# A decoder layer on eight Trainium2 cores: the halo's up projection as four groups of channels instead of two partial sums per side

## The chip, the cores and the metric

The kernel runs on the 8 cores of one Trainium2 chip. Each core computes 64 of the 512 tokens, alone, with no exchange between cores; all of them read the same weights from HBM. The metric is the device time of the slowest core in microseconds (us). A core has five engines that this text speaks of: PE (TensorE, matmuls; PEld are its weight loads), ACT (ScalarE), DVE (VectorE), POOL (GpSimd) and SP (SyncE, which here only issues DMAs).

## The reference, cut to what matters

One layer: an attention mixer, then a ConvGLU, each on an RMS-normed input and added to the residual, and a last RMSNorm. The change lies in the ConvGLU:

```python
D_MODEL, SEQ, D_FF, CONV_WIDTH = 1024, 512, 2816, 3
...
def conv_glu_mlp(h, w_up, conv_w, conv_b, w_down):
    T = h.shape[1]
    u = h @ w_up                                              # (T, 2 * D_FF)
    u_pad = jnp.pad(u, ((0, 0), (CONV_WIDTH - 1, 0), (0, 0)))
    w = conv_w.astype(u.dtype)
    u = sum(w[i] * u_pad[:, i:i + T] for i in range(CONV_WIDTH)) + conv_b.astype(u.dtype)
    a, g = jnp.split(u, 2, axis=-1)                           # the two sides
    return (jax.nn.silu(g) * a) @ w_down
```

All of it is float32. The convolution looks back two tokens. A core therefore needs `u` for its 64 own tokens and for the 2 tokens before them, which are called the halo.

## The kernel before

**Stages.** Keys, values and queries come first (to about 67 us of the profiled execution), then compression and scores (to 133 us), the attention output (to 163 us), the up projection (163 to 229 us), the down projection (to 249 us) and the last norm. PE takes its instructions in program order, and every wait is a semaphore written out by hand. Weights come as tiles of 128 x 1024 float32 (512 KB) over SP's queue into a ring of 24 slots; SP issues the load of a tile when PE has released the slot that it goes to (semaphore `whole`).

**Up projection.** The 2816 channels of each side are 22 blocks of 128, worked in six chunks: five of 4 blocks (512 channels of each side) and one of 2 blocks (256). For a chunk, each of the 8 slices `k` of 128 input channels has `2 * w` weight columns: first `w` of the value side, then `w` of the gate side. PE goes through a chunk twice:

1. Own tokens (L1162): the 64 tokens of slice `k` are the stationary operand, `w` weight columns stream past. The two sides go to the two halves of the PSUM partitions.
2. Halo (L1177): 32 tokens are stationary (2 of them are used, `HTOK = 32` is the width of a quarter of the array), and the same weights stream again. The output has four quarters of 32 PSUM partitions. Before the change a quarter holds one side's `w` channels, summed over the even or over the odd slices `k`: two partial sums for each side, which DVE adds later.

After a chunk ACT scales both results into SBUF (`u_tok` at L628, `uh_tok` at L629). In the middle of the next chunk's own tokens (after `k == 3`) PE runs `channels(c)`: it turns both results, block by block, from token rows into channel rows with 128 x 128 transposes, own tokens into bank `tr[0]` (L1145), halo into bank `tr[1]` (L1146). Then ACT copies the own tokens to `uT` (`channels_first`, L522 is its helper's line), DVE adds the halo's two partial sums into the first two columns of `uT` (`conv_halo`: a copy at L849, a wait for itself, an add at L851), POOL begins the convolution (L473) and DVE ends it (L862). The last chunk's `channels` runs inside the down projection, after its second tile. The down projection (L1187) uses one weight tile for each block of 128 channels.

`halo_tokens` (L922), used earlier in the kernel for the query and the output projection, already has four quarters of 256 different columns each.

Of the kernel before, what the change touches and what calls it, by code (L numbers as in the profile page):

```python
# [22 lines left out]
ALU = mybir.AluOpType  # L23
ACT = mybir.ActivationFunctionType
# [3 lines left out]
P = 128  # L28
T = 512
D = 1024  # L30
KT = D // P
# [23 lines left out]
HALO = TAPS - 1  # L55
# [24 lines left out]
CHUNK = 4  # L80
CHUNK_BLOCKS = [CHUNK] * (FT // CHUNK) + [FT % CHUNK]
CHUNKS = len(CHUNK_BLOCKS)
SIDES = 2
DH, DQ = D // 2, D // 4
HTOK = 32
# [18 lines left out]
def up_tile(c, k):  # L104


    w = CHUNK_BLOCKS[c] * P * SIDES
    return N_UP + sum(CHUNK_BLOCKS[:c]) * SIDES + k * w // D, k * w % D
# [28 lines left out]
def slot_of(n):  # L137

    first_late = N_W1 + RING
    if n < first_late:  # L140
        return n % RING, n - RING if n >= RING else None
    if n < first_late + LATE:
        return RING + n - first_late, None
    return slot_of(n - RING - LATE)[0], n - RING - LATE
# [20 lines left out]
def build(nc):  # L165
# [12 lines left out]
    with ExitStack() as ctx:  # L178
# [17 lines left out]
        def sem(name):  # L196
            return ctx.enter_context(nc.semaphore(name))
# [12 lines left out]
        u_factor = sb("u_factor", [P, 2])  # L210
# [17 lines left out]
        hT2h = at(off + 2 * size([P, KT, Q]), "hT2h", [P, KT, HTOK])  # L228
# [16 lines left out]
        def late_sb(name, shape, dt=F32):  # L245
            after[0] += size(shape)
            assert after[0] <= off + size([P, BRANCHES, TB, GROUPS, GQ])
            return at(after[0] - size(shape), name, shape, dt)

        aT = late_sb("aT", [P, FT, OWN])  # L250
        u_tok, uh_tok = late_sb("u_tok", [P, 2, CHUNK * P]), late_sb("uh_tok", [P, 2, CHUNK * P])
        uT = late_sb("uT", [P, 2, SIDES, CHUNK, Q])
        conv, th = late_sb("conv", [P, 2, SIDES, CHUNK, OWN]), late_sb("th", [P, 2, CHUNK, OWN])
        fgain = late_sb("fgain", [P, DH])
# [5 lines left out]
        slots = [sb(f"slot{s}", [P, D]) for s in range(RING)]  # L260
        slots += [at(late + s * D * 4, f"slot{RING + s}", [P, D]) for s in range(LATE)]

        bank = [ctx.enter_context(nc.psum_tensor(f"bank{n}", [P, 512], F32)) for n in range(8)]
        sc, tr = bank[4:6], bank[6:8]
# [11 lines left out]
        own_out, rows_made, rows_ready, uh_copied, uhT_done = sem("own_out"), sem("rows_made"), sem("rows_ready"), sem("uh_copied"), sem("uhT_done")  # L276
# [225 lines left out]
        def _(act):  # L502
            a = nc.scalar
# [68 lines left out]
            src = tr[1][:, 0:DQ].rearrange("p (k q t) -> p q k t", k=2, t=HTOK)  # L572
            for g in range(GROUPS):
                e = g // 2
# [4 lines left out]
            for h in range(2):  # L579
                r = slice(HD * h, HD * h + HD)  # L580
                c = 64 + GATES // 2 * h
# [38 lines left out]
            def u_copy(c):  # L620

                w = CHUNK_BLOCKS[c] * P
                wait_used(act, last_up_tile(c))
                if c == 0:
                    act.wait_ge(u_factor_done, 2)
                if c >= 2:
                    act.wait_ge(uT_ready, c - 1)
                a.activation(u_tok[:, c % 2, 0:w], bank[c % 2][:, 0:w], ACT.Identity, scale=u_factor[:, 0:1]).then_inc(u_copied, 1)  # L628
                a.activation(uh_tok[:, c % 2, 0:w], bank[2 + c % 2][:, 0:w], ACT.Identity, scale=u_factor[:, 1:2]).then_inc(uh_copied, 1)  # L629

            def gate_silu(c):
                act.wait_ge(conv_done, convs(c))
# [23 lines left out]
        def _(dve):  # L656
            v_ = nc.vector
# [41 lines left out]
            for g in range(GROUPS):  # L699
# [3 lines left out]
                for c in range(2):  # L703
                    r = slice(HD * c, HD * c + HD)
# [137 lines left out]
            def conv_halo(c):  # L842

                n = CHUNK_BLOCKS[c]
                dve.wait_ge(uT_ready, c + 1)
                src = tr[1][:, 0:n * P].rearrange("p (b e s t) -> p e s b t", b=n, e=2, s=SIDES)
                if c:
                    dve.wait_ge(conv_done, convs(c - 1))
                v_.tensor_copy(uT[:, c % 2, :, 0:n, 0:HALO], src[:, 0, :, :, 0:HALO]).then_inc(uhT_done, 1)  # L849
                dve.wait_ge(uhT_done, 2 * c + 1)  # L850
                v_.tensor_tensor(uT[:, c % 2, :, 0:n, 0:HALO], src[:, 1, :, :, 0:HALO], uT[:, c % 2, :, 0:n, 0:HALO], ALU.add).then_inc(uhT_done, 1)  # L851

            def conv_end(c):

# [33 lines left out]
        def _(pe):  # L888
            t_ = nc.tensor
# [39 lines left out]
            for g in range(GROUPS):  # L929
                project(N_KCVC + g, bank[g])  # L930
                if g == GROUPS - 2:
# [7 lines left out]
                    for q in range(4):  # L939
                        m = t_.matmul(sc[0][HTOK * q:HTOK * q + HTOK, TB + 1:TB + 2], sq[:, 0, Q0:Q0 + HTOK], ones[:, 0:1], start=True, stop=True)  # L940
# [12 lines left out]
            for k in range(KT):  # L953
                t_.matmul(sc[1][0:OWN, 0:GATES], hq[:, k, HALO:Q], wg[:, k, :], start=(k == 0), stop=(k == KT - 1))
                m = t_.matmul(sc[1][OWN:OWN + HTOK, 0:GATES], hq[:, k, 0:HTOK], wg[:, k, :], start=(k == 0), stop=(k == KT - 1))
# [4 lines left out]
            for k in range(4):  # L960
                m = t_.transpose(tr[0][:, k * P:(k + 1) * P], q_tok[:, k * P:(k + 1) * P], ident[:, :])
            m.then_inc(qT_ready, 1)
            for k in range(2):
                m = t_.transpose(tr[1][:, k * P:(k + 1) * P], qh_tok[:, k * P:(k + 1) * P], ident[:, :])  # L964
# [87 lines left out]
            for i in range(4):  # L1052
                s = parts(N_V + i)
                for t in range(TB):
# [3 lines left out]
                    for kk in range(2):  # L1058
                        k = 2 * i + kk
                        for h_, w_ in ((hT_h, wh), (hT_l, wh), (hT_h, wl)):  # L1060
                            m = t_.matmul(bank[t][:, :], h_[:, k, ts], w_[:, s, 512 * kk:512 * kk + 512],  # L1061
                                          start=(k == 0 and h_ is hT_h and w_ is wh), stop=(k == KT - 1 and w_ is wl))
# [15 lines left out]
            for c in range(2):  # L1078
# [3 lines left out]
                for m_ in range(CJ):  # L1082
                    n = N_W1 + 4 * c + m_ // 4
                    if m_ % 4 == 0:
                        wait_tile(pe, n)
                    for h in range(HH):
                        w = slots[slot_of(n)[0]][:, m_ % 4 * HID + h * P:m_ % 4 * HID + h * P + P]
                        m = t_.matmul(bank[2 * c + h][:, 0:P], w, blk[:, c, m_, :, :].rearrange("p g n -> p (g n)"), start=(m_ == 0), stop=(m_ == CJ - 1))  # L1088
# [13 lines left out]
            for h in range(PAIRS):  # L1102

                for b in range(BRANCHES):
                    for k in range(TB):
                        for g in (2 * h, 2 * h + 1):
                            t_.matmul(bank[h][half(g), 0:GQ], v[:, k, b * KV + g * HD:b * KV + g * HD + HD], pt[:, b, k, g, :],  # L1107
                                      start=(b == 0 and k == 0), stop=False)
                for g in (2 * h, 2 * h + 1):
                    m = t_.matmul(bank[h][half(g), 0:GQ], vc[:, g * HD:g * HD + HD], pc_T[:, g, :], start=False, stop=True)  # L1110
# [3 lines left out]
            for j in range(KT):  # L1114
# [3 lines left out]
                m = own_tokens(N_OUT + j, sc[0], oT[:, j, :], j == 0, j == KT - 1)  # L1118
            m.then_inc(own_out, 1)
            for j in range(KT):  # L1120
                halo_tokens(N_OUT + j, sc[1], oT[:, j, :], j == 0, j == KT - 1)
                if j == R - 1:
                    pe.wait_ge(x1_done, 1)
                    for k in range(4):
                        m = t_.transpose(tr[0][:, k * P:(k + 1) * P], x1[:, k * P:(k + 1) * P], ident[:, :])
# [9 lines left out]
            def channels(c):  # L1135

                pe.wait_ge(u_copied, c + 1)
                pe.wait_ge(uh_copied, c + 1)
                if c == 0:
                    pe.wait_ge(hT2_done, 2)  # L1140
                else:
                    pe.wait_ge(uT_done, c)
                    pe.wait_ge(uhT_done, 2 * c)
                for b in range(CHUNK_BLOCKS[c]):
                    t_.transpose(tr[0][:, b * P:(b + 1) * P], u_tok[:, c % 2, b * P:(b + 1) * P], ident[:, :])  # L1145
                    m = t_.transpose(tr[1][:, b * P:(b + 1) * P], uh_tok[:, c % 2, b * P:(b + 1) * P], ident[:, :])  # L1146
                m.then_inc(uT_ready, 1)

            for c in range(CHUNKS):
                w = CHUNK_BLOCKS[c] * P  # L1150
                if c >= 2:
                    pe.wait_ge(u_copied, c - 1)
                    pe.wait_ge(uh_copied, c - 1)
                elif c == 0:
                    pe.wait_ge(hT2_done, 1)
                def side(k, z):
                    n, col = up_tile(c, k)
                    return slots[slot_of(n)[0]][:, col + w * z:col + w * z + w]
                for k in range(KT):
                    wait_tile(pe, up_tile(c, k)[0])  # L1160
                    for z in range(SIDES):
                        t_.matmul(bank[c % 2][OWN * z:OWN * z + OWN, 0:w], hT2[:, k, :], side(k, z), start=(k == 0), stop=(k == KT - 1))  # L1162
                    if k == 3 and c == 0:
                        halo_channels()
                    elif k == 3:
                        channels(c - 1)
                    if k == 5 and c == 0:
                        pe.wait_ge(rows_made, 6)
                        pe.wait_ge(x1_squared, 2)
                        t_.matmul(sc[1][:, DQ:DQ + 1], halves[:, :], sumsq[:, TB + 2:TB + 3], start=True, stop=True)  # L1170
                        t_.matmul(sc[1][:, DQ + 1:DQ + 2], quarters[:, :], sumsq[:, TB + 3:TB + 4], start=True, stop=True).then_inc(rows_ready, 1)
                if c == 0:
                    pe.wait_ge(hT2_done, 2)
                for k in range(KT):
                    for z in range(SIDES):
                        r = HTOK * (SIDES * (k % 2) + z)
                        m = t_.matmul(bank[2 + c % 2][r:r + HTOK, 0:w], hT2h[:, k, :], side(k, z), start=(k < 2), stop=(k >= KT - 2))  # L1177
                    if k == KT - 1 or up_tile(c, k)[0] != up_tile(c, k + 1)[0]:
                        m.then_inc(whole, 1)
            for f in range(FT):  # L1180
# [5 lines left out]
                for h in range(2):  # L1186
                    m = t_.matmul(sc[0][OWN * h:OWN * h + OWN, :], aT[:, f, :], slots[slot_of(N_DOWN + f)[0]][:, 512 * h:512 * h + 512],  # L1187
                                  start=(f == 0), stop=(f == FT - 1))
# [103 lines left out]
```

## Time and profile before

| | us |
|---|---|
| median of 3 runs | 256.92 (255.82 to 257.19) |
| the profiled execution, its own time | 256.68 |
| span of its slowest core (core 2), first to last instruction | 254.8 |
| spans of the 8 cores | 251.0 to 254.8 |

The profiled execution's own time is 1.9 us more than its longest span; that part is start and end around the instructions. Rows of the profile and of the trace are those of core 2. PE's float32 matmuls appear as two records each; a transpose is one record.

### The profile page before, as it was taken

The page shows a single profiled execution, that of the slowest core. Times are in us where ns is not written, and L with a number is a line of the kernel's source. Part 1 is how long each engine was busy: PE and PEld are TensorE (multiplying, and loading weights), DVE is VectorE, ACT ScalarE, POOL GpSimd, SP SyncE. Part 2 cuts the span into 40 slices and gives each one's busy share as a digit, 9 for nine tenths or more (in the row PEclk, how much of TensorE's full clock was granted, in tenths as well). Part 3 has the DMA queues.
Part 4 walks back from the last instruction along what each step waited for, and adds up shares of the span by engine and source line. Part 5 has one row for each costly group of instructions (what it writes and reads, how often), then busy time and mean ns, then how long its engine had stood idle before and what let it go on. Part 6 is the DMA issues. An engine that isn't in the chain of part 4 may idle for free.

```text
span 254.8 us, 3714 instructions; the slowest of 8 cores (251.0 to 254.8 us)
## 1 busy us (share of the span) xinstructions
PE 239.4 (94%) x1477; PEld 141.5 (56%) x1477; DVE 98.4 (39%) x248; ACT 68.6 (27%) x131; POOL 57.0 (22%) x111
## 2 busy tenths in 40 slices
PE   8679999999999999997959999999999999999991
PEld 8458873678888887664749643432333323253330
DVE  3463619313543101465486310200436262558002
ACT  3459012183212113655323310101020303032001
POOL 3001060005950000226580000010505051452000
PEclk9889999979999999999997999999999999999998
DMA  7999970699834202999995000699999999999921
GB/s 172 269 306 316 319 290 3 148 303 319 285 97 149 87 0 74 259 313 325 331 330 185 0 3 0 177 272 349 314 313 366 321 334 334 305 310 329 347 101 41
DMA packets 16577, 57.93 MB, mean 227 GB/s; under 512 B 1840, under 2 KB 2480, under 8 KB 16560
## 3 DMA queue, kind: packets, MB, share of 16 engines
q1 hardware_dynamic: 15840, 56.50, 69.6%
q10 hardware_dynamic: 720, 1.20, 1.6%
q8 instruction: 12, 0.20, 0.3%
q14 instruction: 5, 0.04, 0.0%
HBM read 57.43 MB, written 0.26 MB: 226 GB/s over the span
## 4 chain that ended last, share of the span: by engine, by line
PE 59%; issue 20%; POOL 7%; DMA 5%; DVE 4%; ACT 2%; SPq 1%; POOLq 0%; DVEq 0%
PE bank L1061 9%; POOL conv L473 7%; PE bank L905 6%; PE bank L915 6%; PE bank L907 5%; PE bank L906 5%; DMA slot<-weights 5%; PE bank L1088 5%; PE bank L1162 4%; PE bank L990 3%; PE bank L1107 3%; PE bank L1015 3%; PE bank L922 3%; PE bank L1177 1%; SPq L372 1%
## 5 line engine op out<-in xcount | busy, mean ns | idle before, releaser
L1162 PE MATMUL bank<-slot,hT 128*64 128x512 f32 (+1 forms) x192 | 40.7, 563 | 0.0
L905 PE MATMUL bank<-hT_h,wh 128*128 128x512 f32 x64 | 26.8, 419 | 3.7 <-DVE hT_l L679 2.3
L473 POOL TENSOR_SCALAR conv<-uT,vec 128x64 f32<-128x64 f32 x44 | 18.6, 441 | 44.0 <-ACT uT L522 44.0
L907 PE MATMUL bank<-hT_l,wh 128*128 128x512 f32 x64 | 25.9, 405 | 0.0
L906 PE MATMUL bank<-hT_h,wl 128*128 128x512 f32 x64 | 25.9, 405 | 0.0
L1162 PEld LDWEIGHTS bank<-slot,hT 128*64 128x64 f32 x192 | 12.6, 136 | 23.1 <-issue 22.2
L515 ACT ACTIVATE wh<-slot 128x1024 fp32r<-128x1024 f32 x12 | 12.7, 1056 | 45.0 <-DMA slot<-weights 25.3
L862 DVE SCALAR_TENSOR_TENSOR conv<-uT,vec,conv 128x64 f32<-128x64 f32 x88 | 21.1, 282 | 8.8 <-POOL conv L473 3.7
L666 DVE TENSOR_TENSOR wl<-slot,wh 128x1024 fp32r<-128x1024 f32 x12 | 15.6, 1303 | 21.7 <-ACT wh L515 21.7
L738 DVE CUSTOM_DVE_ANT_0 prob<-bank,bias 128x512 f32<-128x512 f32 (+1 forms) x17 | 11.1, 688 | 26.6 <-PE bank L990 24.0
L1177 PE MATMUL bank<-slot,hT2h 128*32 128x512 f32 (+1 forms) x192 | 20.1, 560 | 0.0
L1187 PE MATMUL bank<-slot,aT 128*64 128x512 f32 x88 | 19.3, 594 | 0.0
L1088 PEld LDWEIGHTS bank<-blk,slot 128*128 128x128 f32 x128 | 15.2, 191 | 7.0 <-issue 6.9
L456 POOL TENSOR_TENSOR blk<-c,vec 128x256 f32<-128x256 f32 x16 | 13.4, 880 | 24.0 <-PE bank L964 24.0
L429 POOL TENSOR_TENSOR rstd_tok<-meansq,half_pow 128x6 f32<-128x6 f32 (+2 forms) x3 | 2.6, 873 | 65.9 <-DVE meansq L840 37.4
L1088 PE MATMUL bank<-blk,slot 128*128 128x128 f32 x128 | 17.0, 282 | 0.0
L905 PEld LDWEIGHTS bank<-hT_h,wh 128*128 128x128 f32 x64 | 12.6, 198 | 7.7 <-issue 2.1
L440 POOL TENSOR_SCALAR bias<-tab 128x512 f32<-128x512 f32 (+1 forms) x9 | 6.6, 740 | 40.7 <-DVE mn L738 40.7
L527 ACT ACTIVATE prob<-prob,mn 128x512 f32<-128x512 f32 (+1 forms) x17 | 12.1, 715 | 13.0 <-DVE mn L738 13.0
L628 ACT ACTIVATE u_tok<-bank,u_factor 128x512 f32<-128x512 f32 (+1 forms) x6 | 3.9, 652 | 40.5 <-PE bank L1177 40.5
L906 PEld LDWEIGHTS bank<-hT_h,wl 128*128 128x128 f32 x64 | 12.8, 200 | 2.5
L907 PEld LDWEIGHTS bank<-hT_l,wh 128*128 128x128 f32 x64 | 12.6, 197 | 2.8
(173 smaller groups left out, 314.5 us busy)
## 6 DMA issues: line engine op xcount, KB each, us to landing
slot<-weights SPq DMA_DIRECT2D x102, 512.0 KB, 12.6
xT_s<-xT SPq DMA_DIRECT2D x4, 512.0 KB, 9.7
tab<-positions ACTq DMA_DIRECT2D x1, 673.5 KB, 11.3
x<-x_own SPq DMA_DIRECT2D x1, 256.0 KB, 7.9
fgain<-final_gain SPq DMA_DIRECT2D x1, 256.0 KB, 13.2
out<-result SPq DMA_DIRECT2D x1, 256.0 KB, 2.0
wg<-w_gate ACTq DMA_DIRECT2D x1, 192.0 KB, 8.3
w2k<-w_k ACTq DMA_DIRECT2D x1, 128.0 KB, 12.8
```

Of the source, the lines that this page charges most:

```text
L473: g_.tensor_scalar(conv[:, c % 2, side, b, :], uT[:, c % 2, side, b, HALO:Q], vec[:, V_TAP + 2 * 2 * FT + m:V_TAP + 2 * 2 * FT + m + 1], v ...
L666: v_.tensor_tensor(wl[:, r, :], slots[slot_of(SPLIT[i])[0]][:, :], wh[:, r, :].bitcast(F32), ALU.subtract).then_inc(dve_low, 1)
L862: v_.scalar_tensor_tensor(conv[:, c % 2, side, b, :], uT[:, c % 2, side, b, tap:tap + OWN], gain(V_TAP + tap * 2 * FT + m), conv[:, c % 2, ...
L905: t_.matmul(dst[:, :], wh[:, s, c], hT_h[:, k, :], start=(k == 0), stop=False)
L906: t_.matmul(dst[:, :], wl[:, s, c], hT_h[:, k, :], start=False, stop=False)
L907: m = t_.matmul(dst[:, :], wh[:, s, c], hT_l[:, k, :], start=False, stop=(k == KT - 1))
L915: m = t_.matmul(dst[OWN * z:OWN * z + OWN, :], h[:, HALO:Q], slots[slot_of(n)[0]][:, DH * z:DH * z + DH], start=first, stop=last)
L1061: m = t_.matmul(bank[t][:, :], h_[:, k, ts], w_[:, s, 512 * kk:512 * kk + 512], start=(k == 0 and h_ is hT_h and w_ is wh), stop=(k == KT ...
L1088: m = t_.matmul(bank[2 * c + h][:, 0:P], w, blk[:, c, m_, :, :].rearrange("p g n -> p (g n)"), start=(m_ == 0), stop=(m_ == CJ - 1))
L1162: t_.matmul(bank[c % 2][OWN * z:OWN * z + OWN, 0:w], hT2[:, k, :], side(k, z), start=(k == 0), stop=(k == KT - 1))
L1177: m = t_.matmul(bank[2 + c % 2][r:r + HTOK, 0:w], hT2h[:, k, :], side(k, z), start=(k < 2), stop=(k >= KT - 2))
L1187: m = t_.matmul(sc[0][OWN * h:OWN * h + OWN, :], aT[:, f, :], slots[slot_of(N_DOWN + f)[0]][:, 512 * h:512 * h + 512], start=(f == 0), sto ...
```

## The change

In the halo's pass each quarter now holds another group of channels, summed over all eight slices: quarter `q` gets the columns `w/2 * q` to `w/2 * (q + 1)` of the tile's `2 * w`. Quarters 0 and 1 are the two halves of the value side's channels, 2 and 3 those of the gate side. A full chunk then has 32 matmuls of 256 columns where it had 16 of 512; the last chunk has 32 of 128 where it had 16 of 256. The result in PSUM is half as wide, so the copy to `uh_tok`, the tile itself and the number of its transposes halve, and no partial sums are left to add: DVE makes one copy for each side.

```diff
-        u_tok, uh_tok = late_sb("u_tok", [P, 2, CHUNK * P]), late_sb("uh_tok", [P, 2, CHUNK * P])
+        u_tok, uh_tok = late_sb("u_tok", [P, 2, CHUNK * P]), late_sb("uh_tok", [P, 2, CHUNK * P // 2])
...
-                a.activation(uh_tok[:, c % 2, 0:w], bank[2 + c % 2][:, 0:w], ACT.Identity, scale=u_factor[:, 1:2]).then_inc(uh_copied, 1)
+                a.activation(uh_tok[:, c % 2, 0:w // 2], bank[2 + c % 2][:, 0:w // 2], ACT.Identity, scale=u_factor[:, 1:2]).then_inc(uh_copied, 1)
...
-                src = tr[1][:, 0:n * P].rearrange("p (b e s t) -> p e s b t", b=n, e=2, s=SIDES)
+                src = tr[1][:, 0:n // 2 * P].rearrange("p (b s h t) -> p s h b t", b=n // 2, s=SIDES, h=2)
                 if c:
                     dve.wait_ge(conv_done, convs(c - 1))
-                v_.tensor_copy(uT[:, c % 2, :, 0:n, 0:HALO], src[:, 0, :, :, 0:HALO]).then_inc(uhT_done, 1)
-                dve.wait_ge(uhT_done, 2 * c + 1)
-                v_.tensor_tensor(uT[:, c % 2, :, 0:n, 0:HALO], src[:, 1, :, :, 0:HALO], uT[:, c % 2, :, 0:n, 0:HALO], ALU.add).then_inc(uhT_done, 1)
+                for side in range(SIDES):
+                    v_.tensor_copy(uT[:, c % 2, side, 0:n, 0:HALO].rearrange("p (h b) t -> p h b t", h=2), src[:, side, :, :, 0:HALO]).then_inc(uhT_done, 1)
...
                 for b in range(CHUNK_BLOCKS[c]):
                     t_.transpose(tr[0][:, b * P:(b + 1) * P], u_tok[:, c % 2, b * P:(b + 1) * P], ident[:, :])
+                for b in range(CHUNK_BLOCKS[c] // 2):
                     m = t_.transpose(tr[1][:, b * P:(b + 1) * P], uh_tok[:, c % 2, b * P:(b + 1) * P], ident[:, :])
...
                 for k in range(KT):
-                    for z in range(SIDES):
-                        r = HTOK * (SIDES * (k % 2) + z)
-                        m = t_.matmul(bank[2 + c % 2][r:r + HTOK, 0:w], hT2h[:, k, :], side(k, z), start=(k < 2), stop=(k >= KT - 2))
+                    for q in range(4):
+                        n, col = up_tile(c, k)
+                        m = t_.matmul(bank[2 + c % 2][HTOK * q:HTOK * q + HTOK, 0:w // 2], hT2h[:, k, :],
+                                      slots[slot_of(n)[0]][:, col + w // 2 * q:col + w // 2 * (q + 1)], start=(k == 0), stop=(k == KT - 1))
```

On PE, in the middle of the second chunk's own tokens, the transposes of the first chunk stand before the change as follows (line, operation, output and inputs, rows x columns of the output, and how many alike follow one another):

```order
L1162 MATMUL bank<-slot_120,hT_94 64x512 x2
L1145 MATMUL bank<-ident,u_tok 128x128
L1146 MATMUL bank<-ident,uh_tok 128x128
L1145 MATMUL bank<-ident,u_tok 128x128
L1146 MATMUL bank<-ident,uh_tok 128x128
L1145 MATMUL bank<-ident,u_tok 128x128
L1146 MATMUL bank<-ident,uh_tok 128x128
L1145 MATMUL bank<-ident,u_tok 128x128
L1146 MATMUL bank<-ident,uh_tok 128x128
L1162 MATMUL bank<-slot_121,hT_94 64x512 x2
```

The same place of the changed kernel, where the own tokens' transposes have become line 1144:

```order
L1162 MATMUL bank<-slot_119,hT_94 64x512 x2
L1162 MATMUL bank<-slot_120,hT_94 64x512 x2
L1144 MATMUL bank<-ident,u_tok 128x128 x4
L1146 MATMUL bank<-ident,uh_tok 128x128 x2
L1162 MATMUL bank<-slot_121,hT_94 64x512 x2
L1162 MATMUL bank<-slot_122,hT_94 64x512 x2
```

Eight transposes that took turns between two banks have become four into one bank and then two into the other, at the same place in the stream.

On PE, the halo of the last chunk before the change, between its own tokens and the first two tiles of the down projection:

```order
L1162 MATMUL bank<-slot_128,hT_94 64x256 x4
L1177 MATMUL bank<-slot_125,hT2h 32x256 x4
L1177 MATMUL bank<-slot_126,hT2h 32x256 x4
L1177 MATMUL bank<-slot_127,hT2h 32x256 x4
L1177 MATMUL bank<-slot_128,hT2h 32x256 x4
L1187 MATMUL bank<-slot_129,aT 64x512 x2
```

The same place of the changed kernel, where the down projection has become line 1188:

```order
L1162 MATMUL bank<-slot_128,hT_94 64x256 x4
L1177 MATMUL bank<-slot_125,hT2h 32x128 x8
L1177 MATMUL bank<-slot_126,hT2h 32x128 x8
L1177 MATMUL bank<-slot_127,hT2h 32x128 x8
L1177 MATMUL bank<-slot_128,hT2h 32x128 x8
L1188 MATMUL bank<-slot_129,aT 64x512 x2
```

Here the matmuls have doubled and their columns halved; nothing else has moved between them.

## Rows read from the trace of the kernel before

**Rows 1.** The page's head, and PE's row: busy us (share of the span) and instructions.

```profile
span 254.8 us, 3714 instructions; the slowest of 8 cores (251.0 to 254.8 us)
...
PE 239.4 (94%) x1477; PEld 141.5 (56%) x1477; DVE 98.4 (39%) x248; ACT 68.6 (27%) x131; POOL 57.0 (22%) x111
```

**Rows 2.** Stretches of core 2: second chunk, last chunk, down projection, end.

```profile
core 2: us, PE busy (x) PEld busy (x) DVE busy (x) ACT busy (x) POOL busy (x), PEclk, DMA share, GB/s
...
175.20:186.93 11.73, 11.73 (x77) 3.88 (x73) 4.19 (x18) 1.87 (x3) 3.35 (x8) 1.00 0.99 327
...
222.21:228.85 6.64, 6.64 (x76) 3.91 (x72) 2.92 (x10) 2.17 (x4) 2.93 (x8) 1.00 1.00 310
228.85:248.74 19.89, 19.85 (x96) 6.56 (x92) 5.69 (x24) 1.84 (x5) 2.28 (x6) 1.00 0.76 256
248.74:254.80 6.06, 0.38 (x2) 0.30 (x2) 1.60 (x3) 0.72 (x2) 0.55 (x1) 0.86 0.11 43
```

**Rows 3.** PE's waits from 160 us to the end: us, times, longest.

```profile
PE bank L1191 <- ACT sq L653: 1.5, 1, 1.5
```

**Rows 4.** PE in order of time over the second chunk: start, us, what, xcount.

```profile
175.16 3.65 PE L1162 MATMUL bank<-slot,hT 128*64 128x512 f32 x16
178.75 0.33 PE L1145 MATMUL bank<-ident,u_tok 128*128 128x128 f32 x1
178.91 0.27 PE L1146 MATMUL bank<-ident,uh_tok 128*128 128x128 f32 x1
...
179.57 0.27 PE L1146 MATMUL bank<-ident,uh_tok 128*128 128x128 f32 x1
179.77 3.65 PE L1162 MATMUL bank<-slot,hT 128*64 128x512 f32 x16
183.35 3.64 PE L1177 MATMUL bank<-slot,hT2h 128*32 128x512 f32 x32
186.93 0.65 PE L1162 MATMUL bank<-slot,hT 128*64 128x512 f32 x2
```

**Rows 5.** PE in order of time, transposes of the residual into one bank, and after them.

```profile
160.92 0.66 PE L1125 MATMUL bank<-ident,x 128*128 128x128 f32 x4
161.50 1.93 PE L922 MATMUL bank<-slot,oT 128*32 128x256 f32 x32
```

**Rows 6.** PE in order of time, the query projection's halo, and what follows.

```profile
44.80 3.66 PE L922 MATMUL bank<-slot,hq 128*32 128x256 f32 x64
48.39 0.26 PE L954 MATMUL bank<-wg,hq 128*64 128x48 f32 x1
```

**Rows 7.** PE in order of time, the last chunk's halo, and what follows.

```profile
226.99 1.93 PE L1177 MATMUL bank<-slot,hT2h 128*32 128x256 f32 x32
228.85 1.94 PE L1187 MATMUL bank<-slot,aT 128*64 128x512 f32 x8
```

**Rows 8.** PE in order of time, matmuls of few columns with 32 stationary columns.

```profile
31.09 0.24 PE L940 MATMUL bank<-ones,sq 128*32 128x1 f32 x8
...
136.39 1.36 PE L1035 MATMUL bank<-w2v,gel 128*32 128x64 f32 x16
```

**Rows 9.** Groups by shape from 170 us: xcount, busy us, mean ns, idle before.

```profile
L629 ACT ACTIVATE uh_tok<-bank,u_factor 128x512 f32<-128x512 f32 x5 | 3.4, 680 | 0.0
...
L851 DVE TENSOR_TENSOR uT<-bank,uT 128x16 f32<-128x16 f32 x5 | 0.9, 176 | 0.2
L849 DVE COPY uT<-bank 128x16 f32<-128x16 f32 x5 | 0.9, 175 | 16.4 <-PE bank L1146 16.4
...
L629 ACT ACTIVATE uh_tok<-bank,u_factor 128x256 f32<-128x256 f32 x1 | 0.5, 467 | 0.0
```

**Rows 10.** ACT in order of time: the copy of the first chunk's halo.

```profile
175.91 0.68 ACT L629 ACTIVATE uh_tok<-bank,u_factor 128x512 f32<-128x512 f32 x1
```

**Rows 11.** The end of the weight stream: stretches, columns as in Rows 2.

```profile
243.00:245.70 2.70, 2.70 (x16) 0.95 (x14) 0.00 (x0) 0.00 (x0) 0.00 (x0) 1.00 0.34 137
245.70:248.80 3.10, 3.00 (x14) 0.72 (x10) 0.06 (x1) 0.00 (x0) 0.00 (x0) 1.00 0.00 0
```

**Rows 12.** PE in order of time, the last two tiles of the down projection.

```profile
246.81 1.89 PE L1187 MATMUL bank<-slot,aT 128*64 128x512 f32 x8
```

## The prediction

> **What bounds the kernel now.** The page comes first: PE is busy for 239.4 of the 254.8 us of the slowest core's span, 94% [rows 1]. A share is only a mean, so the next view is the table of stretches, laid over the stages that the change touches. Through the up projection PE is busy for all of every stretch (11.73 of 11.73 us in the second chunk, 6.64 of 6.64 in the last), and in the down projection for 19.85 of 19.89; DVE, ACT and POOL are each busy for less than half of it; the granted clock is 1.00, the higher of its two levels (2.4 GHz), until 248.74 [rows 2]. A busy PE can still hide a wait behind a modelled end, so the list of waits is third: from 160 us on PE waits once, for 1.5 us, at the last norm [rows 3]. The order of time over one chunk is fourth. Each piece there starts where the one before it lets it: own tokens at 175.16, eight transposes at 178.75, own tokens at 179.77, halo at 183.35, the next chunk at 186.93 [rows 4]. Nothing but PE's own stream sets the pace from 160 us to 248.7. What follows, 6.06 us of norm and store [rows 2], does not change. So an instruction taken out of PE's stream here should come off the time in full, and one taken off ACT or DVE should come off nothing.
>
> **The change part by part.** *Transposes.* A full chunk loses two of its eight, the last chunk one of its four: 5 x 2 + 1 = 11. In a row, one starts (179.57 - 178.91) / 6 = 0.11 us after the other [rows 4]. This price was read where the destinations alternate between two banks; after the change four go to one bank, then two to the other. Four into one bank take 161.50 - 160.92 = 0.58 us with the entry and exit, eight in two banks 179.77 - 178.75 = 1.02 [rows 4, 5]; the difference of four is 0.44, again 0.11 each, so one bank costs no more. The term is 11 x 0.11 = -1.21 us. Its cover is nil: PE has no idle time there for them to lie in.
>
> *The halo's matmuls, full chunks.* The trace shows 32 records of 512 columns now, 3.64 us from the first start to the last end [rows 4]. Afterwards there are 64 records of 256 columns with 32 stationary columns, four quarters in turn. This very shape is in the trace already: the query projection's halo, 64 records, 3.66 us [rows 6]. The columns that stream are the same and the cost follows them: +0.02 us a chunk, +0.10 for five. The weight loads double too, but they are among those 64 and already paid there.
>
> At this place the Trainium skill speaks against the change. "TensorEngine Tiling (Array Packing)", section "Performance Considerations", gives each matmul an overhead of about 60 cycles, so that one column takes as long as 60, and warns against cutting a dimension that is already small. By the 2.4 GHz level this would be an estimated 25 ns for a record, and 192 added records would cost an estimated 4.8 us: 260.3 us. The two rows above say 0.02 us for 32 added records, under 1 ns each, so the trace does not agree where 256 columns stream.
>
> *The last chunk's halo.* Here 32 records of 256 columns, 1.93 us [rows 7], become 64 of 128, a shape which this trace does not have in four quarters. By the streamed columns it stays at 1.93, or 30 ns a record. Bounds from the nearest rows: below, nothing is gained, since the columns are the same. Above, if a record cannot follow faster than in the 256-column halo, 3.66 / 64 = 57 ns, the piece takes 3.66 us, +1.73 [rows 6, 7]; if it follows as in the farther row of 64 columns, 1.36 / 16 = 85 ns [rows 8], it takes 5.44, +3.51. The row of one column is nearer to the streaming end: eight records in four quarters, first start to last end, in 0.24 us, 30 ns each with the drain included [rows 8]. The 85 ns row writes one quarter only, so that nothing of it runs side by side, while the one-column row has this kernel's pattern of quarters. I take the streaming end with the same small addition as a full chunk, +0.02.
>
> *ACT and DVE.* The halo's copy shrinks from 680 to about 467 ns a chunk [rows 9]. The first one ends at 175.91 + 0.68 = 176.59, and PE reads it in the transposes at 178.75 [rows 4, 10]: 2.2 us of cover, PE's own tokens, so nothing is gained. If that cover were gone, the gain would be 0.2 us a chunk. DVE's copy and add (175 and 176 ns [rows 9]) become two copies of half the elements, without the wait of DVE for itself. PE does not wait for DVE in this stage [rows 3], so this is 0. No wait is added anywhere.
>
> *Weights.* SP issues loads when the halo's pass releases slots; a shorter PE stream releases them earlier, but the queue is full (DMA share 0.99 to 1.00 [rows 2]), so the transfers end about when they end now. The DMA share falls to 0.34 in 243.00 to 245.70 and to 0.00 after [rows 11], so the last tile is there by 245.7 at the latest. PE comes to the last tile half way through its last eight records, at about 246.81 + 0.86 = 247.67 [rows 12]: 2.0 us of margin, of which the change eats about 1.1. Cost 0, but this is the cover to watch.
>
> **Sum.** -1.21 + 0.10 + 0.02 = -1.09 us. Against the profiled execution's own 256.68 us (span 254.8 and 1.9 around it) this gives 255.59. The median of the runs shown, 256.92, lies 0.24 us above that execution, and the runs span 1.37 us. About 0.5% (1.28 us) is what a measurement of this kernel can tell from no change, and the sum, 0.42% of the profiled execution and 0.52% from the median, stands right at this edge.
>
> **The rivals.**
>
> *A. The last chunk's quarters are too short.* With 128 columns a record may not cover its weight load. The price is any spacing between 30 and 85 ns. At 57 ns, +1.73 in place of +0.02, the time is 257.3 us, within 0.5%. At 85 ns it is 256.68 - 1.21 + 0.10 + 3.51 = 259.1, slower by 0.9%. It decides for slower by over 0.5% from a piece 2.4 us longer than now, 68 ns a record. The one-column row speaks against it; nothing in the trace excludes the middle. 0.08, of which 0.03 is slower.
>
> *B. Every added record has a price.* 192 records are added (5 x 32 and 32). At 1.21 / 192 = 6 ns each the gain is gone. At the 30 ns of the one-column row, nothing overlapped, it would be 5.8 us: 256.68 - 1.21 + 5.8 = 261.3, slower. Rows 6 against rows 4 say under 1 ns. 0.02. This is the Trainium skill's rule from above, as a case.
>
> *C. The weight stream becomes the bound.* If transfers end a microsecond or two later than in this profile, PE waits for the last tiles and the gain stops at the margin: 255.6 to 256.7 us, "same". Against it: 2.0 us of margin on the slowest core. 0.06.
>
> *D. The gain does not reach the end:* another wait behind PE's stream takes the place of the transposes, 256.7 us. No wait is seen after 160 us [rows 3], and the whole chain from the halo to the down projection is one engine's. 0.03.
>
> **How the numbers follow.** The sum's own case holds 0.81. Its time is 255.6 us, its own range 254.9 to 256.3 for the spread between runs. Since the sum lies so close to the edge, the case is split nearly evenly, 0.43 faster and 0.38 within 0.5%. With A's other 0.05, C and D the middle holds 0.52; A's 0.03 and B's 0.02 are slower, 0.05. The range goes from 254.7 to 257.1: it takes in the own case, C and D, and the lower half of A; A's upper half and B are left out.
>
> **What would show each step.** In the changed trace: L1146 with 11 records for 22, and 0.80 us from the first transpose of a chunk to the next own tokens, for 1.02. Chunks 11.56 us apart, for 11.76 (186.93 - 175.16 = 11.77 here). L1177 with 384 records, 3.66 us in a full chunk and 1.95 in the last; a last piece above 2.5 us is A, full chunks above 3.9 are B. PE still busy for all of each stretch to the down projection; a PE gap ended by a DMA in the down projection is C. The copy of L629 near 467 ns with nothing earlier on PE for it. The prediction is wrong if PE's stream in the up projection shrinks by something other than 1.1 us, or shrinks by that and the time does not follow.

## The result, and the profile after

The changed kernel takes 254.74 us (median of 17 runs, 254.18 to 255.29), the kernel before 256.01 (17 runs, 255.00 to 257.19). The ratio is 0.9948, 95% interval [0.9935, 0.9961]: faster by 0.52%, give or take 0.13%. (The quotient of the two medians is 0.9950.) Ratios leave out executions in which the cores of one die ran clearly longer at a lower clock. The forecast was 255.6 us and, as the likeliest, a change within 0.5%.

The page's head and PE's row of the changed kernel, whose slowest core is core 7:

```profile
span 252.9 us, 4076 instructions; the slowest of 8 cores (249.2 to 252.9 us)
...
PE 238.7 (94%) x1658; PEld 146.6 (58%) x1658; DVE 97.9 (39%) x248; ACT 67.3 (27%) x131; POOL 56.8 (22%) x111
```

The stretches that answer to [rows 2] and [rows 11]: second chunk, last chunk, down projection, the end, and the end of the weight stream.

```profile
core 7: us, PE busy (x) PEld busy (x) DVE busy (x) ACT busy (x) POOL busy (x), PEclk, DMA share, GB/s
174.36:185.92 11.56, 11.56 (x106) 4.73 (x102) 4.09 (x18) 1.65 (x3) 3.34 (x8) 1.00 0.99 320
220.62:227.06 6.44, 6.44 (x106) 4.44 (x102) 2.79 (x10) 1.96 (x4) 2.96 (x8) 1.00 1.01 330
227.06:246.85 19.79, 19.73 (x95) 6.45 (x91) 5.60 (x25) 1.73 (x5) 2.25 (x5) 1.00 0.75 257
246.85:252.90 6.05, 0.38 (x2) 0.30 (x2) 1.59 (x3) 0.72 (x2) 0.55 (x1) 0.68 0.11 43
241.00:244.00 3.00, 3.00 (x16) 1.01 (x14) 0.00 (x0) 0.00 (x0) 0.00 (x0) 1.00 0.34 139
244.00:246.80 2.80, 2.79 (x14) 0.72 (x10) 0.00 (x0) 0.00 (x0) 0.00 (x0) 1.00 0.00 0
```

PE is still busy all through the up projection, at the same clock, and the second chunk is 0.2 us shorter. PE's order of time over that chunk, with the last chunk's halo below, answers to [rows 4] and [rows 7]:

```profile
174.36 3.65 PE L1162 MATMUL bank<-slot,hT 128*64 128x512 f32 x16
177.95 0.66 PE L1144 MATMUL bank<-ident,u_tok 128*128 128x128 f32 x4
178.44 0.38 PE L1146 MATMUL bank<-ident,uh_tok 128*128 128x128 f32 x2
178.75 3.65 PE L1162 MATMUL bank<-slot,hT 128*64 128x512 f32 x16
182.33 3.66 PE L1177 MATMUL bank<-slot,hT2h 128*32 128x256 f32 x64
185.92 3.65 PE L1162 MATMUL bank<-slot,hT 128*64 128x512 f32 x16
...
225.18 1.95 PE L1177 MATMUL bank<-slot,hT2h 128*32 128x128 f32 x64
227.06 1.94 PE L1188 MATMUL bank<-slot,aT 128*64 128x512 f32 x8
```

From the first transpose to the next own tokens it is 178.75 - 177.95 = 0.80 us, where it was 1.02. The halo of a full chunk lasts 3.66 us for 64 records, where it was 3.64 for 32; that of the last chunk 1.95, where it was 1.93. PE's list of waits from 155 us on answers to [rows 3] and has nothing new:

```profile
PE bank L1192 <- ACT sq L653: 1.5, 1, 1.5
```

To see all of it at once, take the stage from PE's first own-token matmul of the up projection to the last norm's matmul. The kernel before, core 2:

```profile
163.37 0.65 PE L1162 MATMUL bank<-slot,hT 128*64 128x512 f32 x2
...
250.24 0.38 PE L1191 MATMUL bank<-sumsq,halves 128*128 128x1 f32 x2 [1.55 <-ACT sq L653]
```

The changed kernel, core 7 (its start, 162.55, comes from the same view):

```profile
162.55 3.65 PE L1162 MATMUL bank<-slot,hT 128*64 128x512 f32 x16
...
248.34 0.38 PE L1192 MATMUL bank<-sumsq,halves 128*128 128x1 f32 x2 [1.55 <-ACT sq L653]
```

That is 86.87 us before and 85.79 after: 1.08 us, or 0.42% of 256.01. On the other seven cores of either profile the stage lasts the same to 0.01 us (86.87 or 86.88; 85.79 or 85.80). So the trace shows the whole sum of the prediction, -1.09, and the question that is left is small: the median fell by 1.27 us. Is the other 0.19 real, or how the runs fell?

The profile says how much there is to fall. Cores 1 and 7 of the changed kernel, span and mean granted clock:

```profile
core 1: 249.2 us, clock 0.998
core 7: 252.9 us, clock 0.979
```

Core 1 runs the same stage, but reaches it 3.70 us earlier:

```profile
158.85 3.65 PE L1162 MATMUL bank<-slot,hT 128*64 128x512 f32 x16
...
244.65 0.38 PE L1192 MATMUL bank<-sumsq,halves 128*128 128x1 f32 x2 [1.55 <-ACT sq L653]
```

Core 7 ran at the lower clock level (0.50, 1.2 GHz) in two stretches ahead of the stage:

```profile
51.00:54.40 3.40, 3.40 (x10) 2.64 (x11) 0.82 (x1) 3.35 (x6) 0.00 (x0) 0.50 0.91 304
132.92:136.30 3.38, 3.38 (x22) 3.05 (x21) 2.69 (x7) 1.20 (x2) 0.00 (x0) 0.50 0.71 292
```

Core 1 did not, in the same program:

```profile
51.00:54.40 3.40, 3.40 (x17) 2.76 (x16) 0.00 (x0) 3.37 (x3) 0.00 (x0) 1.00 0.91 308
130.00:136.00 6.00, 5.75 (x58) 5.49 (x59) 5.01 (x12) 3.48 (x7) 0.00 (x0) 1.00 0.29 103
```

Just before the first stretch PE's stream is thin on core 7 (matmuls of 48 columns), and just before the second PE waits 3.07 us for ACT. Core 1 has the same thin stream and the same wait of 3.07 us, up to 130.25, and keeps the clock, so these alone do not decide which core drops. Of the eight cores the two without any such stretch, 1 and 2, reach the stage at 158.85 and 159.01 us; the five that drop between 130 and 136 us (three of them also near 12 us) reach it at 160.85 to 161.66, and core 7, which drops at 51 and 133 us, at 162.55. By the mean clocks of the cores, which of them drop also changes from one execution to the next. The metric is the slowest of eight such draws.

### The profile page after: what moved, and what is told of

Read it like the earlier page. It is cut to its first block, busy times and chain, and to the rows that moved or that the text cites. A ratio compares the mean times of both kernels' runs of the same rounds, so it can differ in the third digit from the quotient of the medians.

```text
span 252.9 us, 4076 instructions; the slowest of 8 cores (249.2 to 252.9 us)
## 1 busy us (share of the span) xinstructions
PE 238.7 (94%) x1658; PEld 146.6 (58%) x1658; DVE 97.9 (39%) x248; ACT 67.3 (27%) x131; POOL 56.8 (22%) x111
## 4 chain that ended last, share of the span: by engine, by line
PE 59%; issue 20%; POOL 7%; DMA 4%; DVE 4%; ACT 2%; SPq 1%; POOLq 0%; DVEq 0%
PE bank L1060 9%; POOL conv L473 7%; PE bank L904 6%; PE bank L914 6%; PE bank L905 5%; PE bank L906 5%; PE bank L1087 5%; DMA xT_s<-xT 4%; PE bank L1162 4%; PE bank L989 3%; PE bank L1106 3%; PE bank L921 3%; PE bank L1014 3%; PE bank L1177 1%; PE bank L953 1%
## 5 line engine op out<-in xcount | busy, mean ns | idle before, releaser
L1177 PE MATMUL bank<-slot,hT2h 128*32 128x256 f32 (+1 forms) x384 | 20.3, 363 | 0.0
L1177 PEld LDWEIGHTS bank<-slot,hT2h 128*32 128x32 f32 x384 | 11.6, 110 | 10.5 <-issue 4.4
```

What stands on the lines that cost most here:

```text
L1177: m = t_.matmul(bank[2 + c % 2][HTOK * q:HTOK * q + HTOK, 0:w // 2], hT2h[:, k, :], slots[slot_of(n)[0]][:, col + w // 2 * q:col + w // 2 ...
```

## The experiments

**Theory 1**: the gain is PE's stream alone, 1.08 us; the rest is the draw ahead of the stage. **Theory 2**: 0.2 us more is real and comes from the shorter copies on ACT and DVE.

**The kernel before against itself** (no edit).

> The kernel before, timed against itself. It tells how far a ratio strays here without any change. Theory 1 (the whole gain is PE's shorter stream in the up projection, 1.08 us from the first own-token matmul to the last norm's on the slowest core; what the median shows beyond it, 0.2 us, comes from which cores fall to the lower clock ahead of that stage): ratio 1.000, with a spread of 0.1 to 0.15%, the stage 86.87 us as before. Theory 2 (the shorter copies on ACT and DVE give the other 0.2 us): the same 1.000, but with a spread too small to hide 0.08%.

Measured: 0.9999 [0.9979, 1.0019], stage 86.87 to 86.88 us on all cores. A ratio here has an interval of 0.2% to either side, so one ratio cannot show the 0.08% that divides the theories. The two theories expect the same here; the run sets the scale for the others.

**The changed kernel again** (no edit).

> The changed kernel once more, beside its variants. Theory 1: the stage lasts 85.79 us again and the ratio to before lies around 0.9957 (1.09 of 256.0 us), anywhere from 0.9945 to 0.997 in one measurement. Theory 2: it stays at 0.9948 or below, since 0.2 us more than the stage are real.

Measured: 0.9960 [0.9943, 0.9976], stage 85.79 to 85.80. Near what theory 1 expects; theory 2's 0.9948 lies inside the interval, so this does not decide.

**The transposes put back** (an edit of the changed kernel).

```diff
-                for b in range(CHUNK_BLOCKS[c] // 2):
-                    m = t_.transpose(tr[1][:, b * P:(b + 1) * P], uh_tok[:, c % 2, b * P:(b + 1) * P], ident[:, :])
+                n = CHUNK_BLOCKS[c] // 2
+                for b in range(2 * n):
+                    m = t_.transpose(tr[1][:, b * P:(b + 1) * P], uh_tok[:, c % 2, b % n * P:(b % n + 1) * P], ident[:, :])
```

> The changed kernel with the number of halo transposes put back: each block of the halo is transposed twice, the second time into columns that nobody reads (11 transposes more, nothing else). The halo's 64 short matmuls a chunk, the shorter copies on ACT and DVE and the smaller tile stay. Theory 1: the gain is gone. The stage lasts 86.99 us (85.79 and 11 x 0.11), 0.12 above before, which is the price of the 192 added records; ratio 1.0005, same. Theory 2: the 0.2 us from ACT and DVE remain, ratio 0.9995 or below.

Measured: 1.0007 [0.9987, 1.0027]. PE in order of time in this kernel, the start of the stage, the transposes of the second chunk, and the end of the stage:

```profile
162.53 3.65 PE L1163 MATMUL bank<-slot,hT 128*64 128x512 f32 x16
...
177.93 0.66 PE L1144 MATMUL bank<-ident,u_tok 128*128 128x128 f32 x4
178.42 0.60 PE L1147 MATMUL bank<-ident,uh_tok 128*128 128x128 f32 x4
178.95 3.65 PE L1163 MATMUL bank<-slot,hT 128*64 128x512 f32 x16
...
249.53 0.38 PE L1193 MATMUL bank<-sumsq,halves 128*128 128x1 f32 x2 [1.55 <-ACT sq L653]
```

The stage is 87.00 us: 1.21 above the changed kernel, 0.13 above before, and the transposes take 1.02 again. With their number back the gain is gone, while everything else of the change is still there. That is theory 1's number, and it shows the two terms apart: the transposes -1.21, the 192 added records +0.13.

**ACT's and DVE's work put back** (an edit of the changed kernel).

```diff
-... late_sb("uh_tok", [P, 2, CHUNK * P // 2])
+... late_sb("uh_tok", [P, 2, CHUNK * P])
...
+                a.activation(uh_tok[:, c % 2, w // 2:w], bank[2 + c % 2][:, 0:w // 2], ACT.Identity, scale=u_factor[:, 1:2])
                 a.activation(uh_tok[:, c % 2, 0:w // 2], bank[2 + c % 2][:, 0:w // 2], ACT.Identity, scale=u_factor[:, 1:2]).then_inc(uh_copied, 1)
...
                 for side in range(SIDES):
+                    if side:
+                        dve.wait_ge(uhT_done, 2 * c + 1)
```

> The changed kernel with ACT's and DVE's work put back: ACT copies the halo's half-wide result twice (once into columns that nobody reads), the tile has its old size, and DVE waits for its first copy ahead of the second. PE's stream is that of the changed kernel. Theory 1: as the changed kernel, ratio to before 0.9957 within 0.0013, the stage 85.79 us, since the copy ends 2 us ahead of the transposes that read it. Theory 2: 0.2 us slower than the changed kernel.

Measured: 0.9946 [0.9927, 0.9965], stage 85.79 to 85.80. ACT in order of time, first chunk:

```profile
173.31 0.69 ACT L628 ACTIVATE u_tok<-bank,u_factor 128x512 f32<-128x512 f32 x1 [10.85 <-PE bank L1180]
173.90 0.47 ACT L629 ACTIVATE uh_tok<-bank,u_factor 128x256 f32<-128x256 f32 x1
174.25 0.47 ACT L630 ACTIVATE uh_tok<-bank,u_factor 128x256 f32<-128x256 f32 x1
```

The second copy ends at 174.72, some 2 us ahead of the transposes, and nothing is lost. This kernel measured no slower than the changed one (0.9946 for 0.9960), where theory 2 asked for 0.2 us more; the two intervals are too wide for that alone to decide. The stage decides: the copies lie inside it, and it is as long with the work put back as without, to 0.01 us. Theory 2 falls.

**Eight times as many transposes as the change took out, added** (to the kernel before: each transpose of `channels` three times over, 88 more).

```diff
-                for b in range(CHUNK_BLOCKS[c]):
+                for b in 3 * list(range(CHUNK_BLOCKS[c])):
                     t_.transpose(tr[0][:, b * P:(b + 1) * P], u_tok[:, c % 2, b * P:(b + 1) * P], ident[:, :])
```

> The kernel before with each transpose of channels made three times over (16 more in a full chunk, 8 in the last, 88 in all, into the same columns). It takes the price of a transpose at the end of the kernel with eight times the change's number. Theory 1: 88 x 0.109 = +9.6 us, ratio 1.0375, and a stage of 96.5 us; PE sets the pace for all of it. A price of 0.13 us each, which the whole measured gain of 1.3 us would need from 11 of them less 0.12, would be +11.4 us, ratio 1.0447.

Measured: 1.0364 [1.0315, 1.0412]. The stage's first and last matmul in this kernel:

```profile
161.59 3.65 PE L1162 MATMUL bank<-slot,hT 128*64 128x512 f32 x16
...
258.07 0.38 PE L1191 MATMUL bank<-sumsq,halves 128*128 128x1 f32 x2 [1.55 <-ACT sq L653]
```

96.48 us, 9.61 more than before: 0.109 us for each of 88. The time agrees with 1.0375 and excludes 1.0447, so a transpose costs at the end of the kernel what it costs in the row. Eleven are 1.20 us.

**The transposes moved to the boundary between own tokens and halo** (an edit of the changed kernel).

```diff
                     if k == 3 and c == 0:
                         halo_channels()
-                    elif k == 3:
-                        channels(c - 1)
...
                 if c == 0:
                     pe.wait_ge(hT2_done, 2)
+                else:
+                    channels(c - 1)
                 for k in range(KT):
```

> The changed kernel with the transposes of a chunk moved from the middle of the next chunk's own tokens to their end, between own tokens and halo. The own tokens are then one run of 32 records, and PE changes between matmuls of 64, 128 and 32 stationary columns three times a chunk instead of four. In the trace each run of matmuls costs 0.14 to 0.15 us beyond the steady pace of its records (six transposes at 0.11 are 0.66, the next own tokens start 0.80 after the first). If that is a price of the change of shape, five chunks save 5 x 0.145 = 0.72 us beside the changed kernel: the stage 85.07 us, ratio to before 0.993. If it is only the latency of the pipeline, which the next run overlaps anyway, nothing changes: 0.9957. If the later convolution or the last weight tile (1.9 us of margin in the changed kernel) is late, PE shows a gap in the down projection.

Measured: 0.9930 [0.9897, 0.9963], stage 85.04 or 85.05 us on six cores, 85.28 and 85.45 on the others. PE on the slowest core (core 3), one chunk and the last tile:

```profile
174.46 7.09 PE L1162 MATMUL bank<-slot,hT 128*64 128x512 f32 x32
181.48 0.66 PE L1144 MATMUL bank<-ident,u_tok 128*128 128x128 f32 x4
181.97 0.38 PE L1146 MATMUL bank<-ident,uh_tok 128*128 128x128 f32 x2
182.28 3.66 PE L1177 MATMUL bank<-slot,hT2h 128*32 128x256 f32 x64
185.87 7.09 PE L1162 MATMUL bank<-slot,hT 128*64 128x512 f32 x32
...
245.46 1.08 PE L1188 MATMUL bank<-slot,aT 128*64 128x512 f32 x4 [0.18 <-DMA slot<-weights]
```

A chunk takes 11.41 us where it took 11.56, so ending one run of matmuls and starting another has a price of 0.15 us. On this core the last row shows the rival that the prediction called C: PE waits for the last weight tile. The 0.75 us less in PE's stream do not use up the margin by themselves; here the transfers also end later, at about 245.0 us, where they ended by 243.4 on the changed kernel's core 7, which began the stage at nearly the same time (162.55 us; 162.64 here). Why they do stays open. On core 4, which loses 0.23 us, the trace lists no wait.

**One break less in the first chunk, on top of that.**

```diff
-                    if k == 3 and c == 0:
-                        halo_channels()
                     if k == 5 and c == 0:
+                        halo_channels()
                         pe.wait_ge(rows_made, 6)
```

> As the kernel with the transposes at the boundary, and in the first chunk the two transposes of the halo's residual are moved from after the fourth slice to after the sixth, where two small sums already break the own tokens: one break less. If a change of shape has a price of 0.145 us, the stage is 84.92 us, ratio to before 0.9925; if not, as the kernel with the transposes at the boundary. The halo's channels are then ready later, about 0.6 us after the transposes, still ahead of the halo's matmuls, which come 1.9 us after the break.

Measured: 0.9910 [0.9874, 0.9945], stage 84.69 to 84.70 us on all cores: 0.34 less than at the boundary, not 0.12 to 0.15. PE in order of time:

```profile
162.73 5.37 PE L1162 MATMUL bank<-slot,hT 128*64 128x512 f32 x24
168.03 0.44 PE L1131 MATMUL bank<-ident,x1h 128*128 128x128 f32 x2
168.31 0.28 PE L1167 MATMUL bank<-sumsq,halves 128*128 128x1 f32 x2
168.45 0.36 PE L1168 MATMUL bank<-sumsq,quarters 128*128 128x1 f32 x2
168.74 1.94 PE L1162 MATMUL bank<-slot,hT 128*64 128x512 f32 x8
```

I had counted one run fewer, but there are two: the own tokens lose a start (0.16 us), and the sums follow the transposes without one. Beside the kernel with the transposes at the boundary, the step from these transposes to the next piece is 0.28 us for 0.36, and from the first sum to the second 0.14 for 0.25.

**Both once more.** The changed kernel a third time, and this last kernel beside it (no edit).

> The changed kernel a third time, for what is left open: whether the time gains more than the 1.08 us that the stage shows. Theory 1 (the stage alone): ratio near 0.9958, and the mean over the measurements of this PE stream drifts towards it. Theory 2 (0.2 us more from elsewhere): 0.995 or below again.

> The kernel with the transposes at the boundary and one break less in the first chunk, timed once more beside the changed kernel. Its stage was 84.70 us, 2.17 below the kernel before and 1.09 below the changed one. If the time follows the stage, ratio to before 0.9915, and 0.9957 to the changed kernel. If the weight stream takes part of it (the last tile landed 0.4 us ahead of its use on one core), up to 0.2% less gain.

Measured: 0.9956 [0.9934, 0.9978] and 0.9905 [0.9875, 0.9936]. The last kernel is the fastest of all that ran: its stage is 84.70 us on six cores, 85.19 and 85.34 on two, where PE again waits for the last weight tile, against 85.79 for the changed kernel. The two intervals touch at their ends (0.9934 and 0.9936), so the order of the two kernels rests on the stage and on the ratios taken together: 0.9910 and 0.9905, against 0.9946 to 0.9960 for the changed kernel's PE stream.

## Why the prediction was right or wrong

**Transposes, -1.21.** Right: 0.22 us less in a full chunk, 1.21 us between the kernel with them and without, 0.109 each over 88.

**Halo's matmuls, +0.10 and +0.02.** Right: 3.66 us in a full chunk, read from a row of the same shape elsewhere in the trace, and 1.95 in the last chunk, whose shape the trace did not have. Rivals A and B would have shown in these rows and did not: 0.13 us for 192 records. The overhead of about 60 cycles for each matmul that the Trainium skill states ("TensorEngine Tiling (Array Packing)", "Performance Considerations") is not seen in these traces, at 256 columns or at 128.

**ACT and DVE, 0; weights, 0.** Right as costs. The copy came to 468 ns with nothing earlier behind it. The reason given for the weights did not hold: the transfers were to end about when they ended before, and the change to eat 1.1 us of the margin. In finer stretches (columns as in those above) these are the last with any transfer, in the kernel before (core 2), the changed kernel (core 7) and the one with the transposes at the boundary (core 3), and then PE's last tile in the changed kernel:

```profile
245.00:245.40 0.40, 0.40 (x4) 0.14 (x2) 0.00 (x0) 0.00 (x0) 0.00 (x0) 1.00 0.03 10
243.00:243.40 0.40, 0.40 (x4) 0.14 (x2) 0.00 (x0) 0.00 (x0) 0.00 (x0) 1.00 0.13 51
244.60:245.00 0.40, 0.40 (x4) 0.00 (x0) 0.00 (x0) 0.00 (x0) 0.00 (x0) 1.00 0.05 20
...
245.76 1.03 PE L1188 MATMUL bank<-slot,aT 128*64 128x512 f32 x4
```

The margin is 2.3 us before (247.67 - 245.4) and 2.4 after (245.76 - 243.4): measured from the start of the stage, the transfers ended about as much earlier as PE did. On the kernel with the transposes at the boundary it is gone on one core, on the last kernel's second run on two.

**The sum, -1.09.** Right to 0.01 us in the stage.

**Where it was wrong: "About 0.5% (1.28 us) is what a measurement of this kernel can tell from no change", and the sum "stands right at this edge."** From this I split the sum's own case into 0.43 faster and 0.38 within 0.5%, and a change within 0.5% became the likeliest outcome, with 0.52. The 1.37 us were the spread of three single runs; I used it as if it were the error of a comparison. The ratio's interval was 0.13% to either side, and 0.16% to 0.22% in the later runs of this PE stream and of the kernel before against itself, so a gain of 0.42% was clear of no change and should have been put forward as a gain. The kernel moved by 0.52%, four times that 0.13%. On which side of 0.5% it lies is not settled, since the interval goes from 0.39% to 0.65%. That the prediction's "0.52% from the median" is the same figure is chance: it sets a forecast that starts from the execution at 256.68 against a median of 256.92.

**The level**, 255.6 for 254.74, is 0.86 us off for a second reason; the measured median lies 0.16 us below the sum's own range and only 0.04 us inside the stated one. I started from the profiled execution at 256.68. Over 17 runs the kernel before has a median of 256.01, so 0.67 of it is the starting point: an execution whose slowest core was a bad draw (a mean clock of 0.977, the lowest of its eight). The other 0.19 is the difference between -1.08 and -1.27.

Four measurements of the changed kernel's PE stream gave 0.9948, 0.9960, 0.9946 and 0.9956 (the third with ACT's and DVE's work put back). The stage alone is 0.9958, which lies in all four intervals. Their mean, 0.9952, would leave 0.14 us. Taken together, the 49 runs of these four and the 84 of the kernel before differ in their means by 1.16 us, give or take 0.17 (254.72 and 255.88). The stage's 1.08 lies inside that, so no gain beyond the stage is shown; whether a little of it is real stays open. It is not in the stage, and it is not the shorter copies.

## What to carry to other kernels

Where one engine is busy for all of a stage and waits for nothing, count its instructions and price each by the start-to-start step in the trace; here that came out to 0.01 us. Then state the gain against the error of the comparison, not against the spread of single runs, and start from a median over many runs, not from the one that was profiled. A gain on such a stream can use up the lead of the loads behind it, and the lead differs from core to core and from execution to execution: look at the last transfer's margin in each trace.

## What the runs showed that was not expected

Each run of own-token matmuls costs about 0.15 us beyond the pace of its records (7.02 us for 32 records in one run, 3.59 and 3.58 for two runs of 16). Taking one break out of each of five chunks and two out of the first gave 1.09 us, as much as the eleven transposes less the added records.

Stretches of the lower clock ahead of the stage differ from core to core in one execution of one program: the changed kernel's cores reached the up projection between 158.85 and 162.55 us.
